# Exchanging rotary rows by small DMAs instead of by TensorE in a two-layer hybrid decoder step

## What was changed

- The permutation matmuls go. ScalarE's queue issues DMAs that copy 8 partitions each of the keys and queries into a buffer `rot_t` (4 copies for the keys, 4 for two query tiles at n = 11, 4 for the other two at n = 13), after GpSimd has set the buffer to zero at n = 4. VectorE and GpSimd then work on one, two and two tiles with one instruction each, from SBUF.
- The forget gates are moved by one DMA, issued at n = 15.
- The 8 sample columns of the convolution's input lie behind the prompt's 272, so that VectorE writes both with one instruction, and TensorE turns both with 4 transposes instead of 8; ScalarE takes them with one copy.
- The stored prompt values come from `va_rows`, which attention has anyway, by two DMAs; one transpose goes.
- Two matmuls by the identity in the sample attention become transposes; some waits go or move.

```diff
--- before.py
+++ after.py
...
-        u_pad = at("u_pad", [P, KC, HIST + NP], o)
-        u_new = at("u_new", [P, KC, NS], o + KC * (HIST + NP))
+        u_pad = at("u_pad", [P, KC, HIST + T], o)
+        u_new = u_pad[:, :, HIST + NP:HIST + T]
...
-        conv_rows = at("conv_rows", [HIST, C_CONV], zone["scores"][0])
-        conv_rows_s = at("conv_rows_s", [NS, C_CONV], zone["scores"][0] + C_CONV)
-        kv_rows = at("kv_rows", [P, 4 * P], zone["probs_t"][0])
+        conv_rows = at("conv_rows", [HIST + NS, C_CONV], zone["scores"][0])
+        kv_rows = at("kv_rows", [P, 3 * P], zone["probs_t"][0])
+        rot_t = at("rot_t", [P, R_A + 1, T], zone["probs_t"][0])
...
+        f_row = at("f_row", [NH_M, T], o); o += T
...
-        kv_stored = sem("kv_stored", 64)
+        kv_stored = sem("kv_stored", 80)
...
-        rotated = sem("rotated", 5)
-        f_moved = sem("f_moved", 1)
+        rot_in = [sem("rot_in0", 16 * 8), sem("rot_in1", 16 * 4)]
+        f_in = sem("f_in", 16)
...
+                        sp.wait_ge(kv_stored, value("kv_stored", l, 80))
...
-                    sp.dma_start(p_conv[l, 0], conv_rows[:, :]).then_inc(conv_stored, 16)
-                    sp.dma_start(s_conv[l, :, HIST - 1, :], conv_rows_s[:, :]).then_inc(conv_stored, 16)
+                    sp.dma_start(p_conv[l, 0], conv_rows[0:HIST, :]).then_inc(conv_stored, 16)
+                    sp.dma_start(s_conv[l, :, HIST - 1, :], conv_rows[HIST:HIST + NS, :]).then_inc(conv_stored, 16)

                 def store_kv():
                     sp.wait_ge(kv_ready, value("kv_ready", l, 1))
                     sp.dma_start(p_k[l, 0].rearrange("t g d -> t (g d)"), kv_rows[:, 0:P]).then_inc(kv_stored, 16)
-                    sp.dma_start(p_v[l, 0].rearrange("t g d -> t (g d)"), kv_rows[:, P:2 * P]).then_inc(kv_stored, 16)
-                    sp.dma_start(s_k[l, :, WINDOW - 1].rearrange("b g d -> b (g d)"), kv_rows[0:NS, 2 * P:3 * P]).then_inc(kv_stored, 16)
-                    sp.dma_start(s_v[l, :, WINDOW - 1].rearrange("b g d -> b (g d)"), kv_rows[0:NS, 3 * P:4 * P]).then_inc(kv_stored, 16)
+                    sp.dma_start(s_k[l, :, WINDOW - 1].rearrange("b g d -> b (g d)"), kv_rows[0:NS, P:2 * P]).then_inc(kv_stored, 16)
+                    sp.dma_start(s_v[l, :, WINDOW - 1].rearrange("b g d -> b (g d)"), kv_rows[0:NS, 2 * P:3 * P]).then_inc(kv_stored, 16)
+                    sp.wait_ge(kv_ready, value("kv_ready", l, 2))
+                    sp.dma_start(p_v[l, 0, 0:P - N_META].rearrange("t g d -> t (g d)"), va_rows[N_META:P, 1, :]).then_inc(kv_stored, 16)
+                    sp.dma_start(p_v[l, 0, P - N_META:P].rearrange("t g d -> t (g d)"), va_rows[0:N_META, 2, :]).then_inc(kv_stored, 16)
...
-                        turn(work[0][0:HIST, c * P:(c + 1) * P], u_pad[:, c, NP:NP + HIST], ident)
-                        m = turn(work[3][0:NS, c * P:(c + 1) * P], u_new[:, c, :], ident)
+                        m = turn(work[0][0:HIST + NS, c * P:(c + 1) * P], u_pad[:, c, NP:HIST + T], ident)
...
-                def rotate():
-
-                    pe.wait_ge(tables_in, 16)
+                def turn_kv():
+
+                    pe.wait_ge(roped, value("roped", l, 3))
                     pe.wait_ge(hist_ready, value("hist_ready", l, 3))
-                    pe.wait_ge(took_act, value("took_act", l, ACT_NO["qa", 3] + 1))
-                    for i, bank in enumerate((0, 3, 4, 1, 2)):
-                        if bank == 1:
-                            pe.wait_ge(keys_ready, value("keys_ready", l, 2))
-                        src = qa_t[:, i, :] if i < R_A else ka_t[:, :]
-                        mm(work[bank][:, 0:T], con("rot"), src, start=True, stop=True).then_inc(rotated, 1)
-
-                def move_f():
-                    pe.wait_ge(took_dve, value("took_dve", l, DVE_NO["if", 0] + 1))
-                    pe.wait_ge(rope_sin, value("rope_sin", l, 1))
-                    mm(work[0][0:64, 0:T], con("sel_f", 8), if_rows[:, :], start=True, stop=True).then_inc(f_moved, 1)
-
-                def turn_kv():
-
-                    pe.wait_ge(roped, value("roped", l, 5))
                     w0 = NP - WINDOW
                     turn(work[3][:, 0:P], ka_t[:, w0:NP], ident)
-                    turn(work[3][:, P:2 * P], va_t[:, w0:NP], ident)
-                    turn(work[3][0:NS, 2 * P:3 * P], ka_t[:, NP:T], ident)
-                    turn(work[3][0:NS, 3 * P:4 * P], va_t[:, NP:T], ident).then_inc(kv_turned, 1)
+                    turn(work[3][0:NS, P:2 * P], ka_t[:, NP:T], ident)
+                    turn(work[3][0:NS, 2 * P:3 * P], va_t[:, NP:T], ident).then_inc(kv_turned, 1)
                     for i, (t0, n) in enumerate(BLOCKS):
                         m = turn(work[4][0:n, i * P:(i + 1) * P], va_t[:, t0:t0 + n], ident)
                     m.then_inc(kv_turned, 1)
...
+                    pe.wait_ge(keys_ready, value("keys_ready", l, 2))
...
-                    mm(work[2][0:64, 0:P], s_keys[:, :], ident, start=True, stop=True).then_inc(s_turned, 1)
+                    turn(work[2][0:64, 0:P], s_keys[:, :], ident).then_inc(s_turned, 1)

                 def turn_sample_probs():
                     pe.wait_ge(s_self, value("s_self", l, 1))
-                    mm(work[1][:, P:P + 64], s_rows[:, 0:P], ident[0:64, 0:64], start=True, stop=True)
+                    turn(work[1][:, P:P + 64], s_rows[:, 0:P], ident[0:64, 0:64])
...
-                        pe.wait_ge(row_step, value("row_step", l, 1))
...
-                    if n == 14:
-                        rotate()
-                    if n == 15:
-                        move_f()
...
-                    go(conv_rows[:, :], work[0][0:HIST, :], ACT.Copy)
-                    go(conv_rows_s[:, :], work[3][0:NS, :], ACT.Copy).then_inc(hist_ready, 1)
+                    go(conv_rows[:, :], work[0][0:HIST + NS, :], ACT.Copy).then_inc(hist_ready, 1)
+
+                def rotate(src, dst, last, group):
+
+                    act.wait_ge(took_act, value("took_act", l, ACT_NO[last] + 1))
+                    act.wait_ge(rope_cos, value("rope_cos", l, 1))
+                    half = ROT_DIM // 2
+                    for base in range(0, P, DH_A):
+                        for a, b in ((base, base + half), (base + half, base)):
+                            act.dma_start(dst[a:a + half], src[b:b + half]).then_inc(rot_in[group], 16)
+
+                def move_f():
+                    act.wait_ge(took_dve, value("took_dve", l, DVE_NO["if", 0] + 1))
+                    act.dma_start(f_row[:, :], if_rows[NH_M:2 * NH_M, :]).then_inc(f_in, 16)
...
-                    go(kv_rows[:, 0:2 * P], work[3][:, 0:2 * P], ACT.Copy)
-                    go(kv_rows[0:NS, 2 * P:4 * P], work[3][0:NS, 2 * P:4 * P], ACT.Copy).then_inc(kv_ready, 1)
+                    go(kv_rows[:, 0:P], work[3][:, 0:P], ACT.Copy)
+                    go(kv_rows[0:NS, P:3 * P], work[3][0:NS, P:3 * P], ACT.Copy).then_inc(kv_ready, 1)
...
-                    act.wait_ge(f_moved, value("f_moved", l, 1))
-                    go(lf_row[:, :], work[0][0:4, 0:T], ACT.Abs).then_inc(log_step, 1)
+                    act.wait_ge(f_in, value("f_in", l, 16))
+                    go(lf_row[:, :], f_row[:, :], ACT.Abs).then_inc(log_step, 1)
...
-                        act.wait_ge(kv_stored, value("kv_stored", l, 16 * 4))
+                        act.wait_ge(kv_stored, value("kv_stored", l, 80))
...
+                    if n == 11:
+                        rotate(ka_t, rot_t[:, R_A, :], ("ka", 0), 0)
+                        rotate(qa_t[:, 0:2, :], rot_t[:, 0:2, :], ("qa", 1), 0)
+                    if n == 13:
+                        rotate(qa_t[:, 2:4, :], rot_t[:, 2:4, :], ("qa", 3), 1)
+                    if n == 15:
+                        move_f()
...
+                def clear_rotated():
+
+                    pool.wait_ge(took_act, value("took_act", l, ACT_NO["glub", KC - 1] + 1))
+                    pool.memset(rot_t[:, :, :], 0.0).then_inc(rope_cos, 1)
+
                 def rope_cosine():

                     pool.wait_ge(tables_in, 16)
-                    for i in range(5):
-                        q = qa_t[:, i, :] if i < R_A else ka_t[:, :]
-                        pool.wait_ge(rotated, value("rotated", l, i + 1))
-                        tt(q, q, con("cos"), ALU.mult).then_inc(rope_cos, 1)
+                    for i, (q, k) in enumerate(((ka_t[:, :].unsqueeze(1), 1), (qa_t[:, 0:2, :], 2), (qa_t[:, 2:4, :], 2))):
+                        pool.wait_ge(rot_in[i // 2], value(f"rot_in{i // 2}", l, (128, 64)[i // 2]))
+                        tt(q, q, con("cos").unsqueeze(1).to_broadcast([P, k, T]), ALU.mult).then_inc(rope_cos, 1)
...
+                    if n == 4:
+                        clear_rotated()
...
-                        tt(u_pad[:, t, HIST:HIST + NP], src[:, 0:NP], sig_b[:, t, 0:NP], ALU.mult)
-                        o = tt(u_new[:, t, :], src[:, NP:T], sig_b[:, t, NP:T], ALU.mult)
```

(59 more changed lines are left out.)

## What the kernel has to compute

```python
h = rmsnorm(x, w['norm1_g'])
(q_m, k_m, v_m, i_pre, f_pre, o_pre, glu_a, glu_b, q_a, k_a, v_a, g_pre) = split_cols(h @ w['w_in'])
...
lf = jax.nn.log_sigmoid((f_pre + w['b_fgate']).astype(f32))
...
u = glu_a * jax.nn.sigmoid(glu_b)
uc, conv_new = causal_dwconv(u, conv_buf, w['w_dconv'], w['b_dconv'])     # conv_new: the last 30 rows
...
qa = rope(q_a.reshape(bsz, ln, H_A, DH_A), pos)
ka = rope(k_a.reshape(bsz, ln, KV_A, DH_A), pos)
va = v_a.reshape(bsz, ln, KV_A, DH_A)
...
def rope(x, pos):          # the first 16 of a head's 64 dimensions
    half = ROT_DIM // 2
    ...
    x1 = x[..., :half].astype(jnp.float32)
    x2 = x[..., half:ROT_DIM].astype(jnp.float32)
    r = jnp.concatenate([x1 * cos - x2 * sin, x2 * cos + x1 * sin], axis=-1).astype(x.dtype)
    return jnp.concatenate([r, x[..., ROT_DIM:]], axis=-1)
```

## Where the time went without the edit

| | |
|---|---|
| device time, median of 3 (lowest, highest) | 1042.85 (1042.7, 1043.72) us |
| span of the profiled execution | 1039.3 us |
| PE busy | 1011.5 us (97%), 7924 matmuls |
| VectorE (DVE) busy | 771.3 us (74%) |
| ScalarE (ACT) busy | 571.5 us (55%) |
| GpSimd (POOL) busy | 39.1 us (4%) |
| chain that ended last | PE 80%, DVE 8%, ACT 4%, DMA 3%, issue 3% |
| granted TensorE clock | 0.9 or more in all 40 slices |
| HBM traffic | 163 GB/s over the span |

### Its profile

One profiled execution on the slowest core, in us unless ns is written; L12 is line 12 of the kernel. 1 busy time (PEld: TensorE's weight loads), 2 busy tenths in 40 slices (PEclk: granted clock), 3 DMA queues, 4 the chain that ended last, 5 costly groups with the idle time before them and its releaser, 6 DMA issues.

```text
span 1039.3 us, 19632 instructions
## 1 busy us (share of the span) xinstructions
PE 1011.5 (97%) x7924; PEld 965.5 (93%) x7924; DVE 771.3 (74%) x1475; ACT 571.5 (55%) x1079; POOL 39.1 (4%) x55
## 2 busy tenths in 40 slices
PE   7999999999999999999999999999999999999997
PEld 5999889988999999999989998898899999999997
DVE  5587897876787877775575869978678777887653
ACT  5545655646646655553354455556466655665542
POOL 0020000021000000000000200000210000000000
PEclk9999999999999999999999999999999999999999
DMA  9854546456545765655577655464655667666552
GB/s 242 194 127 127 137 108 163 123 144 172 159 141 161 230 202 165 174 160 172 149 193 163 164 113 140 105 179 104 183 169 163 167 164 242 183 183 176 173 172 75
DMA packets 318660, 167.92 MB, mean 162 GB/s; under 512 B 25295, under 2 KB 317503, under 8 KB 318507
## 3 DMA queue, kind: packets, MB, share of 16 engines
q1 hardware_dynamic: 318426, 165.87, 58.5%
q10 hardware_dynamic: 144, 0.80, 0.2%
HBM read 160.11 MB, written 9.71 MB: 163 GB/s over the span
## 4 chain that ended last, share of the span: by engine, by line
PE 80%; DVE 8%; ACT 4%; DMA 3%; issue 3%; SPq 0%; DVEq 0%
PE ps_tile L957 16%; PE ps_tile L958 16%; PE ps_tile L959 16%; PE work L957 7%; PE work L959 7%; PE work L958 7%; DVE w_lo L1859 2%; DMA w_raw<-in_w_in 2%; ACT w_hi L1368 1%; DVE uc L2004 1%; ACT scores L1524 1%; PE work L1191 1%; PE work L1193 1%; DMA w_raw<-in_w_ffn_gate 1%; PE work L1201 1%
## 5 line engine op out<-in xcount | busy, mean ns | idle before, releaser
L1859 DVE TENSOR_TENSOR w_lo<-w_raw,w_hi 128x1024 fp32r<-128x1024 f32 (+1 forms) x288 | 343.4, 1198 | 102.6 <-ACT w_hi L1368 101.7
L1368 ACT ACTIVATE w_hi<-w_raw 128x1024 fp32r<-128x1024 f32 (+1 forms) x288 | 295.5, 1028 | 147.5 <-DMA w_raw<-in_w_in 64.2
L957 PE MATMUL ps_tile<-h_hi,w_hi 128*128 128x280 f32 (+2 forms) x944 | 282.9, 300 | 0.8 <-DVE h_lo L1904 0.8
L958 PE MATMUL ps_tile<-h_lo,w_hi 128*128 128x280 f32 (+2 forms) x944 | 275.6, 292 | 0.0
L959 PE MATMUL ps_tile<-h_hi,w_lo 128*128 128x280 f32 (+2 forms) x944 | 275.4, 292 | 0.0
L957 PEld LDWEIGHTS ps_tile<-h_hi,w_hi 128*128 128x128 f32 (+1 forms) x944 | 178.6, 189 | 7.4 <-issue 5.0
L958 PEld LDWEIGHTS ps_tile<-h_lo,w_hi 128*128 128x128 f32 (+1 forms) x944 | 178.5, 189 | 1.1
L959 PEld LDWEIGHTS ps_tile<-h_hi,w_lo 128*128 128x128 f32 (+1 forms) x944 | 178.0, 189 | 0.6
L2004 DVE SCALAR_TENSOR_TENSOR uc<-u_pad,vec,uc 128x272 f32<-128x272 f32 x240 | 107.1, 502 | 0.1
L957 PE MATMUL ps_tile<-xg_hi,w_hi 128*128 128x280 f32 (+2 forms) x368 | 106.4, 289 | 0.8 <-DVE x L1957 0.8
L959 PE MATMUL ps_tile<-xg_hi,w_lo 128*128 128x280 f32 (+2 forms) x368 | 105.8, 288 | 0.0
(11 more groups left out here) (381 smaller groups left out, 1832.2 us busy)
## 6 DMA issues: line engine op xcount, KB each, us to landing
w_raw<-in_w_in SPq DMA_DIRECT2D x98, 512.0 KB, 4.0
w_raw<-in_w_ffn_gate SPq DMA_DIRECT2D x44, 512.0 KB, 3.9
w_raw<-in_w_ffn_up SPq DMA_DIRECT2D x44, 512.0 KB, 3.9
w_raw<-in_w_ffn_down SPq DMA_DIRECT2D x32, 512.0 KB, 3.6
w_raw<-in_w_out SPq DMA_DIRECT2D x16, 512.0 KB, 3.7
w_raw<-in_w_ffn_down SPq DMA_DIRECT2D x14, 384.0 KB, 3.2
w_raw<-in_w_in SPq DMA_DIRECT2D x20, 256.0 KB, 3.6
c_head<-in_state_mlstm_c SPq DMA_DIRECT2D x8, 512.0 KB, 5.2
```

Of the source, the lines that this page charges most:

```text
L957: mm(out, hi[:, k, :], a_hi[:, k0 + k, f:T], start=first, stop=False, skip_group_check=True)
L958: mm(out, hi[:, k, :], a_lo[:, k0 + k, f:T], start=False, stop=False, skip_group_check=True)
L1368: go(h, r, ACT.Copy).then_inc(w_hi_ready, 1)
L1859: tt(lo, r, h.bitcast(F32), ALU.subtract).then_inc(w_split[n % SLOTS], 1)
```

## Expected

TensorE was taken to bound most of the kernel, with VectorE and a late weight DMA nearly as binding in the thinned stretch. Gains of 2.1 + 1.3 + 0.6 = 4.0 us, plus up to 0.5, gave 1038.6 us, range 1034.8 to 1042.6.

## Measured

New time over old: 1.0057, so slower.

The changed kernel is slower: 1049.33 us (median; 1048.57 to 1050.69) against 1043.12 us (1042.7 to 1043.72) before, a ratio of 1.0057 with a 95% interval of 1.0039 to 1.0074. The forecast was 1038.6 us in a range that ended at 1042.6. The profiled execution's span is 1046.7 us against 1039.3.

What follows compares the result with a forecast made beforehand.

Steps and rivals of the forecast that it cites:

- The size of the removal: Off TensorE per layer: permutations 2.36 us, gate move 0.65, five transposes 0.5, two identity matmuls about 0.2; 3.7, or 7.4 in all.
- the rope would start no later than before: Second layer, before the keys are turned: VectorE starts the rope no earlier than 588.78 us; about 2.1 us of 3.0 left.
- its sum: First layer: rope begun at 77.6 us ends at 81.4, dropped copy and transposes bring 0.5 to 0.9 us; gain about 1.3.
- the predicted 3.8 us: VectorE's rope: 0.43 + 0.45 us for the keys, four two-tile operations at 0.73; in the second layer until 592.6.
- the way to the other side: Twelve issues delay ScalarE's weight rounding, or late copies hold VectorE, then TensorE: 3 us a layer, 1044.7 us; slower: chance 0.10.
- the copies would land in time: Small DMAs hide: a small weight load's 2.88 us is about one piece; last group issued a piece before VectorE wants it.

## Afterwards

### Why the prediction was wrong

1. **The size of the removal was right.** It was argued that 3.7 us a layer leave TensorE: rotation 2.36, gate move 0.65, five transposes and two cheaper ones 0.7. The matmuls went as said, 38 fewer in all. With the small DMAs issued from GpSimd's queue and 12 convolution taps moved behind the rope, so that TensorE hardly waits for the rope, the kernel took 1033.8 us against 1043.3.

2. **The step that failed is that the rope would start no later than before.** The prediction took VectorE's start of the rope as fixed (588.78 us in the second layer) and so allowed TensorE to run into a wait of about 1 us there. In the first layer its sum implies a wait of about 3.4 us, which it didn't name: the rope to end at 81.4 us, and TensorE there at 78.0 once rotation, gate move and the gate move's wait are gone. TensorE ran into 5.6 and 4.8 us.

   In the first layer 4.0 us of this are TensorE's earlier arrival at a point that VectorE sets, and 1.7 a rope that ends later, measured from the point in each layer where the cached keys are turned; in the second layer they are 3.7 and 1.9, less the 0.8 us by which TensorE had come behind the rope before. The rope itself took the predicted 3.8 us in the first layer and 4.6 in the second.

   What made it start late are the DMAs and the wider products, which act on the engines that feed it. The twelve issues a layer take 0.65 us each on ScalarE's queue and hold its weight rounding for 4.0 to 4.8 and 2.7 us at a time; VectorE waits for the rounded weights, 1.1 us in the first layer and 1.7 in the second. And GpSimd's cosine falls on more of VectorE's taps than before: 3.4 us for four in place of 1.73, or 1.2 us more in the first layer and 1.7 in the second. The prediction named the issues as the way to the other side, priced them at 3 us a layer and gave a slower kernel a chance of 0.10; the stretched taps it didn't have. That the copies would land in time was right: in the changed kernel no instruction of the rope waited for a landing on VectorE.

3. **The cost that the prediction didn't have is TensorE's clock, and with it the late rope is the main cause of the slower time.** The sum counted a wait at its own length. Waits of 10.4 us in place of 6.0 for rotation and gate move, 0.9 for the gate move's old wait and 1.4 for transposes eat up the whole gain and 2.1 us more; the clock costs another 7.1. Behind 5.6 us of standing still the granted clock was 0.50 (1.2 GHz of 2.4) for 9.4 us, and 4.7 us of full-speed time went in the first layer, 4.1 in the second, against 0 and 1.7 before: nearly all of the 7.4 us by which the profiled span grew. It is shown by filling the idle time with useless matmuls: with all of it filled, the clock in both stretches stayed at 1.00 and the time fell from 1049.3 to 1042.0 us, although TensorE had 11 us more to do. At 1042.0 us the kernel is no faster than before (1043.3, ratio 0.9995, 0.9975 to 1.0015): what is left at full clock is the gain lost in the wait. The Trainium skill, "TensorE: Matmul & The Clock Gate", section "HAM oscillation — how this bites in real kernels", says that a TensorE kept waiting between groups of matmuls comes back at half its clock; by that rule the trace agrees, 0.50 right behind the wait. The sum of the parts (2.1 and 7.1) is 9.2 us, 1.8 more than the spans differ; where waits elsewhere in the layers took that up wasn't followed.

4. **One cause at a time did not mend it.** Moving 12 taps behind the rope gave 1045.0 us, moving the small DMAs to GpSimd's queue 1046.3, and four DMAs for twelve 1047.9: each left TensorE idle for 3.2 to 5.2 us in a layer, and each kept the lower clock. The first two together gave 1033.8 us (ratio 0.9915, 0.989 to 0.994), with waits of 0.5 and 0.3 us. The same taps with the rotation left on TensorE gave 1037.6 us: 3.8 us is what the small DMAs brought at best, once they held nobody up.

5. **The other parts may have been underrated.** With rotation and gate move left on TensorE they gave 1039.3 us against 1043.3, a ratio of 0.9973 (0.9956 to 0.999), where 0.5 to 1.5 us was expected before that run; the interval reaches from 1.0 to 4.6 us. The sample columns alone gave nothing measurable. Which part gains, and how much, isn't settled.

6. **The cosine.** In the kernel before, VectorE's product with the sine read PSUM and SBUF, and took 0.43 us beside a busy GpSimd. In the changed one it reads SBUF twice; it took 0.43 us beside an idle GpSimd (first layer) and 1.19 us for the same 280 columns beside a busy one (second layer). With the cosine on VectorE, its products and sums kept their own length and the time was 1031.25 us (ratio 0.9905, 0.9872 to 0.9938), against 1033.6 in the same group with the cosine on GpSimd. The Trainium skill, "SBUF — State Buffer", section "Who interferes with whom", has it that a VectorE instruction with two SBUF inputs contends with a GpSimd instruction that reads SBUF, and one with at most one such input does not; the rows agree (0.43 with one input from PSUM, 1.19 with both from SBUF), and so do the taps.

### What to carry to other kernels

Work taken off the engine that bounds a kernel is worth only what its next wait lets through: before counting a saving, follow the engine to the next thing it waits for and ask when that is ready. If it would then stand still for some us, TensorE's lower clock behind the wait can cost nearly as much as the wait itself (4.7 us behind 5.6 here), so give the feeding engines less to do ahead of that point (here 12 taps moved), or leave TensorE its old work. A "free" small DMA is paid for on the queue that issues it, 0.5 to 0.65 us here: issue it where nobody waits for what stands behind it.

### What the runs showed of the hardware

- A DMA of 8 partitions took ScalarE's queue 0.65 us to issue and GpSimd's 0.52; twelve a layer are 7.9 us of ScalarE's queue, which also rounds weights. From GpSimd's queue the copies landed in 1.8 us (8.8 KB) and 2.6 us (17.5 KB) at the median.
- TensorE's granted clock fell to 0.50 in the last 0.8 and 2.0 us of waits of 5.6 and 4.8 us and stayed there for 9.4 and 8.3 us of work. It fell also behind waits of 2.7 and 2.0 us that were followed by the 32 small matmuls (4 columns each) of the sample scores: 1.8 and 1.4 us after TensorE had resumed, and for 6.8 us. In the kernel before it fell in the second layer (0.79 and 0.78 over two stretches of 4 us) with TensorE busy throughout, about 1 us behind the same small matmuls, and not in the first.
- The executions of one kernel differ in this too. Of 20 executions of the kernel before on one chip, the five shortest (1037.1 to 1038.7 us) had a mean granted clock of 0.994 to 0.996, the five longest (1043.0 to 1046.1) one of 0.991 to 0.993.
- GpSimd's multiplication stretches VectorE's work on two SBUF inputs: four taps 1.73 us alone, 3.40 beside two cosine products (0.88 and 1.58 us), 4.70 beside three; a sum of 280 columns 0.45 alone and 1.54 beside it, a product of 560 columns 0.73 and 1.93.
